# A decoder step with 32 experts: the router of the last token tile fed from x before its LayerNorm

## What was changed

The logits of a normalised row can be written as rstd * (x @ (g * W) - mean * sum(g * W)) + sum(b * W) + bias. For tile 1 the change uses this form. `wr_gain` and `wr_bias` are the router's weights times the gain and the bias of the LayerNorm; their sums over the features, and over the partitions by one product with ones (`("fold",)`), give two rows of 32 numbers, `wr_rows`. The gain and bias come as 16 more columns of a constant that is loaded anyway.

Each block of 256 columns of x of tile 1 is transposed as soon as VectorE has added its product to it (`turn_block`), and multiplied by `wr_gain` (`router_block`). The gather of tiles 2 and 0 is cut into pieces that stand between these. `route` for tile 1 makes the logits with two operations in place of one. VectorE does one half of the subtraction of tile 1's LayerNorm ahead of `route` and the rest behind it. The gather of tile 1 takes h and its one-hot in float32 (`last_gather`, `oh1`), eight products in place of sixteen; the two-part split of tile 1 stands later on VectorE, ahead of the gate weights. The token count stands behind the first unit of expert 0. The products without a reader are 5 and 2 in place of 2, 2, 6 and 2.

```diff
--- before.py
+++ after.py
@@ -65,8 +65,8 @@
-            + [("ht", 2, 0), ("ht", 2, 1), ("lg", 2), ("out", 0, 1), ("ht", 0, 0), ("ht", 0, 1), ("out", 1, 1), ("rk", 2)]
-            + [("lg", 0), ("out", 2, 1), ("rk", 0), ("out", 3, 1), ("ht", 1, 0), ("ht", 1, 1), ("lg", 1)]
+            + [("fold",), ("ht", 2, 0), ("ht", 2, 1), ("lg", 2), ("out", 0, 1), ("ht", 0, 0), ("ht", 0, 1), ("out", 1, 1)]
+            + [("rk", 2), ("lg", 0), ("xb", 0), ("out", 2, 1), ("rk", 0), ("xb", 1), ("out", 3, 1), ("xb", 2), ("lg", 1), ("xb", 3)]
...
+OH1 = WRT + 256
+FOLD = BB + 1088
...
+            def turn_block(j):
+
+                pe.wait_ge(freed(("out", j, 1)), NO[("out", j, 1)] // 8 + 1)
+                o = claim(("xb", j))
+                for c in range(2):
+                    f0 = j * 256 + c * 128
+                    last = nc.tensor.transpose(o[:, c * 128:(c + 1) * 128], xr[:, 1, f0:f0 + 128], ident)
+                last.then_inc(full(("xb", j))[0], 1)
+
+            def router_block(j):
+
+                pe.wait_ge(xb_ready, j + 1)
+                for c in range(2 * j, 2 * j + 2):
+                    last = mm(bank(("lg", 1))[:, 0:NE], ot[:, c, 128:256], wr_gain[:, c, :], start=c == 0, stop=c == KC - 1)
+                return last
...
-            def first_gather(tiles, half, first):
-
-                for c in range(4 * half, 4 * half + 4):
+            def first_gather(tiles, chunks):
+
+                for c in chunks:
                     for t in tiles:
                         for a in range(2):
-                            last = mm(ex[6 + half][:, (c % 4) * 128:(c % 4 + 1) * 128], h_parts[a][t][:, c * 128:(c + 1) * 128],
-                                      onehot[:, 0, t, :], start=first and t == tiles[0] and a == 0 and c % 4 == 0,
-                                      stop=not first and a == 1, skip_group_check=True)
-                return last
+                            mm(ex[6 + c // 4][:, (c % 4) * 128:(c % 4 + 1) * 128], h_parts[a][t][:, c * 128:(c + 1) * 128],
+                               onehot[:, 0, t, :], start=t == tiles[0] and a == 0 and c % 4 == 0,
+                               stop=False, skip_group_check=True)
+
+            def last_gather(half):
+
+                for c in range(4 * half, 4 * half + 4):
+                    last = mm(ex[6 + half][:, (c % 4) * 128:(c % 4 + 1) * 128], hrow[:, 1, c * 128:(c + 1) * 128], oh1,
+                              start=False, stop=True, skip_group_check=True)
+                last.then_inc(gathered, 1)
...
@@ -929,6 +962,10 @@
             samples_times("out", 1, ga)
             for j in range(4):
                 tokens_times("out", j, 0, ga)
+            pe.wait_ge(fold_ready, 1)
+            o = claim(("fold",))
+            mm(o[:, 0:2 * NE], cst("ones"), wr_sums.rearrange("p a e -> p (a e)"), start=True, stop=True)\
+                .then_inc(full(("fold",))[0], 1)
             turn_h(2, 1)
             router(2, 2)
             tokens_times("out", 0, 1, ga)
@@ -936,31 +973,36 @@
             tokens_times("out", 1, 1, ga)
             ranks(2, 2)
             router(0, 4)
+            turn_block(0)
             tokens_times("out", 2, 1, ga)
             ranks(0, 3)
+            turn_block(1)
             tokens_times("out", 3, 1, ga)
+            turn_block(2)
+            claim(("lg", 1))
+            router_block(0)
+            router_block(1)
             released(6)
-            released(7)
             pe.wait_ge(rows_zero, 1)
             pe.wait_ge(onehot_early, 1)
             pe.wait_ge(parts_ready, 2)
-            for half in range(2):
-                first_gather(ORDER[:2], half, True)
+            turn_block(3)
+            first_gather(ORDER[:2], range(0, 2))
+            router_block(2)
+            router_block(3).then_inc(full(("lg", 1))[0], 1)
+            first_gather(ORDER[:2], range(2, 4))
+            released(7)
+            first_gather(ORDER[:2], range(4, 8))
+            ranks(1, 4)
             spare = claim(("gwt",))
-            keep_clock(2)
-            turn_h(1, 5)
-            keep_clock(6)
+            keep_clock(5)
+
+            def count_tokens():
+
+                o = claim(("cnt",))
+                for t, (t0, n) in enumerate(TILES):
+                    last = mm(o[0:1, 0:NE], cst("ones", p=n, n=1), msk[0:n, t, :], start=t == 0, stop=t == 2)
+                last.then_inc(full(("cnt",))[0], 1)
...
@@ -1106,8 +1148,10 @@
                     pe.wait_ge(yb_used, 6)
                     pe.wait_ge(ident_ready, 1)
                     pe.wait_ge(gw_step, 2)
+                    pe.wait_ge(onehot_ready, 1)
                     turn_slots(0)
                     pe.wait_ge(onehot_ready, 2)
+                    pe.wait_ge(parts_ready, 3)
                     gather_pair(1)
...
-            pe.wait_ge(onehot_ready, 1)
-            pe.wait_ge(parts_ready, 3)
-            for half in range(2):
-                first_gather(ORDER[2:], half, False).then_inc(gathered, 1)
+            pe.wait_ge(oh1_ready, 1)
+            pe.wait_ge(h_ready, 5)
+            last_gather(0)
+            last_gather(1)
+            keep_clock(2)
             released(0)
             released(1)
-            expert_up(units(True, 0), 0, gathers=1)
+            expert_up(units(True, 0), 0, gathers=1, between=[count_tokens], after=(0,))
...
-            for i, t in enumerate(ORDER):
+            for i, t in enumerate(ORDER[:2]):
                 n = TILES[t][1]
                 act.wait_ge(var_ready, i + 1)
                 A(rstd[0:n], mv[0:n, 1:2], ACT.Sqrt, bias=eps_ln[0:n]).then_inc(std_ready, 1)
@@ -1367,6 +1412,14 @@
                 act.wait_ge(ht_ready, 2 * i + 2)
                 for half in range(2):
                     act.sem_inc(freed(("ht", t, half)), 1)
+            for j in range(4):
+                act.wait_ge(*full(("xb", j)))
+                A(ot[:, 2 * j:2 * j + 2, 128:256], bank(("xb", j))[:, 0:256].rearrange("p (c n) -> p c n", n=128), ACT.Copy)\
+                    .then_inc(xb_ready, 1)
+                act.wait_ge(xb_ready, j + 1)
+                act.sem_inc(freed(("xb", j)), 1)
+            act.wait_ge(var_ready, 3)
+            A(rstd, mv[:, 1:2], ACT.Sqrt, bias=eps_ln).then_inc(std_ready, 1)
...
-                link(V.tensor_tensor(lg[0:n, t, :], bank(("lg", t))[0:n, 0:NE], brt[0:n], ALU.add))
+                if t == 1:
+                    link(V.scalar_tensor_tensor(lg[:, 1, :], wr_rows[:, 0, :], mv[:, 0:1], bank(("lg", 1))[:, 0:NE],
+                                                ALU.mult, ALU.add))
+                    link(V.scalar_tensor_tensor(lg[:, 1, :], lg[:, 1, :], rstd, wr_rows[:, 1, :], ALU.mult, ALU.add))
+                else:
+                    link(V.tensor_tensor(lg[0:n, t, :], bank(("lg", t))[0:n, 0:NE], brt[0:n], ALU.add))
...
             dve.wait_ge(ln1_in, 32)
+            V.tensor_tensor(wr_gain, wrt, cols[:, 26:34].unsqueeze(2).broadcast_to([128, KC, NE]), ALU.mult)
+            link(V.tensor_tensor(wr_bias, wrt, cols[:, 34:42].unsqueeze(2).broadcast_to([128, KC, NE]), ALU.mult))
+            V.tensor_reduce(wr_sums[:, 0, :], wr_gain.rearrange("p c e -> p e c"), mybir.AxisListType.X, ALU.add)
+            V.tensor_reduce(wr_sums[:, 1, :], wr_bias.rearrange("p c e -> p e c"), mybir.AxisListType.X, ALU.add)\
+                .then_inc(fold_ready, 1)
...
             link(centred(xr[0:NS, 2, :], hrow[0:NS, 2, :], NS, 1, ln1[0], rstd[0:NS]))
             scaled(hrow[0:NS, 2, :], NS, rstd[0:NS], ln1[1], h_ready)
             split_h(0, 2)
+            dve.wait_ge(*full(("fold",)))
+            V.tensor_scalar(wr_rows[:, 0, :], bank(("fold",))[:, 0:NE], -1.0, None, ALU.mult)
+            V.tensor_tensor(wr_rows[:, 1, :], bank(("fold",))[:, NE:2 * NE], brt, ALU.add).then_inc(fold_done, 1)
+            dve.wait_ge(fold_done, 1)
+            dve.sem_inc(freed(("fold",)), 1)
...
-                link(centred(xr[:, t, :], hrow[:, t, :], 128, t + 2, ln1[0], rstd))
-                scaled(hrow[:, t, :], 128, rstd, ln1[1], h_ready)
-                split_h(t + 1, t)
+                if t == 0:
+                    link(centred(xr[:, t, :], hrow[:, t, :], 128, t + 2, ln1[0], rstd))
+                    scaled(hrow[:, t, :], 128, rstd, ln1[1], h_ready)
+                    split_h(t + 1, t)
+            dve.wait_ge(ln_step, normed[0])
+            V.bn_aggr(mv, st6).then_inc(var_ready, 1)
+            dve.wait_ge(var_ready, 3)
+            V.scalar_tensor_tensor(hrow[:, 1, 0:512], xr[:, 1, 0:512], mv[:, 0:1], ln1[0][:, 0:512], ALU.subtract, ALU.mult)
+            dve.wait_ge(std_ready, 3)
+            link(V.reciprocal(rstd, rstd))
             route(2, 1)
-            first_onehot(1).then_inc(onehot_ready, 1)
+            link(V.scalar_tensor_tensor(hrow[:, 1, 512:], xr[:, 1, 512:], mv[:, 0:1], ln1[0][:, 512:], ALU.subtract, ALU.mult))
+            for half in range(2):
+                part = hrow[:, 1, half * 512:(half + 1) * 512]
```

(13 more changed lines are left out.)

30 lines of the change are left out of this document (16 added, 14 removed).

## The computation

```python
mix, s_new, buf_new = _mixer(x, s0, buf0, *mix_w)
h = _layer_norm(DEEPNORM_ALPHA * x + mix, ln1_g, ln1_b)
f = _moe(h.reshape(B * L, D), *moe_w).reshape(B, L, D)
y = _layer_norm(DEEPNORM_ALPHA * h + f, ln2_g, ln2_b)
```

```python
y = (xf - mu) * lax.rsqrt(var + LN_EPS) * g + b          # LayerNorm of one row
logits = (x2 @ w_router) + b_router                       # 320 x 32
top_v, top_i = lax.top_k(logits, TOP_K)                   # 4 experts for each token
gate_w = jax.nn.softmax(top_v, axis=-1)
```

## Baseline

| | us |
|---|---|
| median of 3 runs | 1266.03 |
| the three runs | 1265.71, 1266.03, 1268.53 |
| the profiled execution, its own time | 1269.73 |
| its span, first to last instruction | 1268.0 |

### Profiler output for the unedited kernel

One profiled execution on the slowest core, in us unless ns is written; L12 is line 12 of the kernel. 1 busy time (PEld: TensorE's weight loads), 2 busy tenths in 40 slices (PEclk: granted clock), 3 DMA queues, 4 the chain that ended last, 5 costly groups with the idle time before them and its releaser, 6 DMA issues.

```text
span 1268.0 us, 15570 instructions
## 1 busy us (share of the span) xinstructions
PE 1162.3 (92%) x6265; PEld 640.4 (50%) x6265; DVE 467.2 (37%) x796; ACT 248.4 (20%) x407; POOL 27.5 (2%) x44
## 2 busy tenths in 40 slices
PE   6999999999999999998898899989898988898884
PEld 6999999998543433433343234334333423343331
DVE  4575666665533232322222231223222222322135
ACT  4544344420211111111111111111111101110112
POOL 0000100100000000000000000000000000000001
PEclk9999999999899999999999999999999999999997
DMA  9526444692499999999999999999999999999993
GB/s 380 204 101 241 137 170 158 230 365 83 167 428 423 428 427 427 426 428 427 428 428 428 427 428 428 428 427 428 429 427 427 428 429 427 427 428 428 427 424 132
DMA packets 37945, 454.50 MB, mean 358 GB/s; under 512 B 4461, under 2 KB 4589, under 8 KB 9096
## 3 DMA queue, kind: packets, MB, share of 16 engines
q1 hardware_dynamic: 33744, 439.62, 83.0%
q0 software_dynamic: 4160, 14.29, 3.3%
HBM read 447.70 MB, written 6.31 MB: 358 GB/s over the span
## 4 chain that ended last, share of the span: by engine, by line
DMA 51%; PE 44%; DVE 3%; ACT 1%; issue 1%; SPq 0%; DVEq 0%; ACTq 0%
DMA ring<-in_w_gu 31%; DMA ring<-in_w_down 19%; PE bank L1009 13%; PE bank L706 12%; PE bank L1037 6%; PE bank L774 3%; PE bank L749 2%; PE bank L1061 1%; PE bank L982 1%; PE bank L833 1%; PE bank L820 1%; DMA ring<-in_w_mix 1%; PE bank L761 1%; DVE arena L1626 1%; PE bank L823 1%
## 5 line engine op out<-in xcount | busy, mean ns | idle before, releaser
L1009 PE MATMUL bank<-ring,arena 128*64 128x512 f32 x1504 | 339.8, 599 | 44.0 <-DMA ring<-in_w_gu 44.0
L1009 PEld LDWEIGHTS bank<-ring,arena 128*64 128x64 f32 x1504 | 103.7, 137 | 258.7 <-issue 182.8
L1037 PE MATMUL bank<-ring,arena 128*64 128x512 f32 x784 | 178.7, 598 | 18.0 <-DMA ring<-in_w_down 17.7
L706 PE MATMUL bank<-arena_r,ring_r 128*128 128x320 f32 x848 | 182.3, 316 | 0.0
L1865 DVE SCALAR_TENSOR_TENSOR arena_r<-bank,arena,arena_r 64x512 fp32r<-64x512 f32 x62 | 46.4, 749 | 289.5 <-ACT arena_r L1408 289.0
L706 PEld LDWEIGHTS bank<-arena_r,ring_r 128*128 128x128 f32 x848 | 138.7, 188 | 0.6 <-issue 0.4
L1828 DVE COPY arena<-bank 128x512 f32<-128x512 f32 x32 | 22.1, 692 | 290.6 <-PE bank L1009 290.6
L1009 PE MATMUL bank<-arena 128*64 128x512 f32 x528 | 119.8, 596 | 7.7 <-DMA arena<-in_w_gu 7.4
L1037 PEld LDWEIGHTS bank<-ring,arena 128*64 128x64 f32 x784 | 54.1, 136 | 121.9 <-issue 99.3
L1396 ACT ACTIVATE arena<-bank 128x512 f32<-128x512 f32 x32 | 19.1, 598 | 423.4 <-PE bank L1009 423.4
L1499 DVE TENSOR_TENSOR ring_r<-ring,ring_r 128x1024 fp32r<-128x1024 f32 x56 | 67.8, 1224 | 56.5 <-ACT ring_r L1225 56.3
(11 more groups left out here) (258 smaller groups left out, 957.8 us busy)
## 6 DMA issues: line engine op xcount, KB each, us to landing
ring<-in_w_gu SPq DMA_DIRECT2D x94, 2048.0 KB, 35.0
ring<-in_w_down SPq DMA_DIRECT2D x48, 2048.0 KB, 35.1
arena<-in_w_gu SPq DMA_DIRECT2D x33, 2048.0 KB, 35.2
ring<-in_w_mix SPq DMA_DIRECT2D x32, 1024.0 KB, 5.2
arena<-in_w_down SPq DMA_DIRECT2D x15, 2048.0 KB, 35.1
arena<-in_state_gla POOLq DMA_DIRECT2D x4, 1024.0 KB, 6.8
out<-arena POOLq DMA_DIRECT2D x4, 1024.0 KB, 5.6
alone<-in_w_gu SPq DMA_DIRECT2D x1, 2048.0 KB, 9.3
```

Source lines behind the costliest of these rows:

```text
L706: last = mm(o[:, 0:NT], w[a][:, c, f0:f0 + 128], rhs[b][:, c, :], start=c == 0 and a + b == 0, stop=c == chunks - 1 and a == 1)
L1009: last = mm(ex[i][side * CAP:(side + 1) * CAP, :], xgt[:, 2 * j + c, block * CAP:(block + 1) * CAP], w[:, c, i * D + side * 512:i * D + (s ...
L1037: last = mm(out[side * CAP:(side + 1) * CAP, :], actt[:, 4 * j + c, :], w[:, c, side * 512:(side + 1) * 512], start=j == 0 and c == 0, sto ...
```

## A guess before measuring

The prediction took the queue of expert weight loads as the bound, its end being the restart plus a constant. Median 1266.03 less 0.75 of work gave 1265.3, the profiled execution 1265.6; it took 1265.4, range 1261.5 to 1269.0 including two rivals.

## Measured

New time over old: 0.9985, so close to no change.

| | before | after |
|---|---|---|
| median of 20 runs each | 1266.17 us (1265.47 to 1270.37) | 1264.75 us (1263.78 to 1267.86) |
| ratio | | 0.9985, 95% interval 0.9979 to 0.9992 |
| profiled execution, own time | 1269.73 | 1263.78 |
| its span | 1268.0 | 1262.1 |

The kernel is 1.4 us faster, less than the 0.2% that a measurement of a few runs tells from no change, and with twenty runs of each its interval leaves out 1. The page of the profile after shows the same long stretch at 427 GB/s; in the slice ahead of it 226 GB/s stand where 167 stood, since the hole is shorter.

A forecast was written before the change was run, and what follows sets the result against it.

The forecast's parts named there:

- within 0.2%: Outcome of the whole kernel not told from no change, between 1263.5 and 1268.6 us; chance 0.59.
- The bound: Queue of expert weight loads from 340.57 on: 900.1 us to the last landing, then a tail of 27.3 us.
- the restart: SyncE's issue of the next load, waiting for expert 0's second unit; forecast to move from 340.57 to 336.5.
- The fold's place: Fold product behind tile 0's output products delays VectorE's additions and TensorE; with transposed blocks, 1.75 us later, bounds 0.8 to 2.9.
- T: End of the last output product on TensorE, 316.24 before; forecast 318.0.
- From T to the expert: Router, ranks and tile 1's gather up to the first expert product: T + 11.05, where it was T + 14.57.
- Behind it: Expert 0's first two units: the token count between them adds 0.3 us, bounds 0.1 and 0.75.
- The sum of the work: Restart earlier by 0.75 us through work alone, out of 4.1 us in all.
- The clock: Fall before expert 0's first unit costs 3.35 us, in some executions of before only; full in the changed kernel's stretch.
- The first: Rival: the clock falls in every execution of before, so the median loses 4.1 us, to 1261.9; chance 0.20.
- The second: Rival: the clock falls in the changed kernel behind T, costing 3.35 us, to 1268.8; chance 0.17.
- The third: Rival: VectorE's delay before T or a slower float32 gather eats the 0.75, giving 1266.5 to 1267.5; chance 0.16.

The follow-up runs named there:

- fold_early: Changed kernel with the fold's product on TensorE ahead of tile 0's four output products, not behind them; median 1263.81 us, ratio 0.9982 to the kernel before.
- before_look1: Kernel before, with one two-column copy of slot weights in place of two copies, run again for another trace; traced execution 1266.05 us.
- before_again: Kernel before, with one two-column ScalarE copy of slot weights in place of two copies; median 1268.37 us, ratio 1.0008.
- no_fillers: Changed kernel without the 5 and the 2 products that nobody reads; median 1266.09 us, ratio 0.9996 to the kernel before.
- route_last: Changed kernel with VectorE doing tile 1's whole LayerNorm ahead of the routing decision; median 1266.72 us, ratio 1.0001 to the kernel before.
- two_parts: Changed kernel with tile 1 gathered from two float32r parts as before, its split ahead of its ranks; median 1269.84 us, ratio 1.0023 to the kernel before.
- before_look2: Kernel before, with one two-column copy of slot weights in place of two copies, run once more for a further trace; traced execution 1268.56 us.

## Review

### Why the prediction was right, and where its terms were off

The forecast was 1265.4, the measured median 1264.75, inside its range; the case "within 0.2%" came true, in its faster half. The number came closer than the working behind it: the gain of work was forecast at half its size, and both are small beside 1265. The trace's next load came at 334.68 and not at 336.5, but 1.14 of these 1.8 us lie ahead of tile 0's last output product (294.81 and 295.95), where the executions scatter.

- **The bound.** Right: 927.4 us from the restart to the end in both kernels, 927.4 to 927.9 in all traces; they differ by up to 8.9 us ahead of it.
- **The fold's place.** The mechanism was right: VectorE waits, adds four products in a row, TensorE waits for tile 0. T moved by 1.40 and not 1.75: 0.26 for the fold's product (forecast 0.3), 0.79 for what the waits cost, which is what fold_early gives back (0.95 with the late mask), and 0.35 for the two transposed blocks, which is what stays in fold_early (0.5). One reading was wrong without weight in the sum: in the kernel before, not only the last addition of tile 0 waited for TensorE, but also the third, at 292.60, for 2.19 us.
- **From T to the expert.** Forecast T + 11.05, measured T + 10.55. The logits came at T + 3.1 and not 3.5: half of a router product takes 0.8 to 0.9 on the path, not 1.0. VectorE was last before the gather, as said, and the gather with the two fillers took 2.45, as forecast (324.60 to 327.05). Five fillers took 1.39; the forecast's 1.1 does not follow from its own row (1.62 for six gives 1.35). That cost nothing, as they stand in the wait.
- **Behind it.** The token count costs 0.5 between the expert's start and the load (7.63, and 7.12 in before_look1), forecast 0.3.
- **The sum of the work.** Forecast 0.75, measured 1.51. The bounds held it; the term of T and the term behind T were each too pessimistic by 0.35 and 0.5, and the comparison value of before, T + 13.8, is T + 13.97 in the trace without a fall; the count took 0.2 back.
- **The clock.** Right that it falls in some executions of before only, and that its price there is 3.2 us when the fall is long (forecast 3.35). Wrong that the times lie in two places by that one cause: a short fall costs 1.6, and a fall at 36 us costs 1.5 in the mixer. The profiled execution of before happened to hold the long one. In the changed kernel both traces are at full clock from T to the second unit, as forecast.
- **The Trainium skill.** "TensorE: Matmul & The Clock Gate", section "What's actually happening", has the number of slow matmuls at the start vary between runs of the same kernel. Four traces of the kernel before show such a scatter in the middle of the kernel: no fall, a short one and a long one behind T (0.86 and 0.72 over 326 to 338), and one in the mixer (0.57 from 36 to 40).
- **The rivals.** The first (the fall in every execution) is out by before_look1. The second (a fall in the changed kernel's stretch) did not decide: both its traces have the clock full, though a transposed block and router products stand right behind T, and the 4 of 20 runs above 1267.0 have no trace that says why. But it was near: without the fillers, with a wait of 0.81 for the mask, or with one of 2.27 for the split, the clock fell in the one trace taken of each. The third (the 0.75 eaten) is out.

### What to carry to other kernels

Where a saturated queue of loads restarts at one instruction, price an edit by the distance to that instruction, in traces of the same kernel with and without a fall of the clock, and not by the executions' times. An operation that is hidden in one order (the split here) can be worth its whole length in the next, so try parts of a change alone and taken out. A wait of TensorE that costs nothing by itself can cost by the clock: fill it with work that has to be done anyway, as the token count here, before filling it with products that nobody reads. But a fall does not need a wait: the one at 36 us came behind products of 16 partitions, with TensorE busy throughout. And the mean clock of a whole execution does not tell where it fell, nor whether that cost anything.

### What the runs showed of the hardware

- The clock fell to half in five of these traces between 325 and 338 us, in a short fall (0.86, 0.86 and 0.88 over 326 to 338 us: before_again, no_fillers, route_last) or a long one (0.72: before, two_parts), and in two at 36 us (0.57 and 0.58 over 36 to 40: before_look2, two_parts). The price is what dense products then take more: 1.6 and 3.2 us behind T in the kernel before. At 1150 us it fell in the trace of the changed kernel and cost nothing.
- A float32 product of 128 columns stands in the trace as two passes, 0.127 us each (16 in 2.03 to 2.05), and a float32r product as one of 0.124 (16 in 1.98): the eight float32 products take as long as the sixteen they replace.
- Two executions of the changed kernel differed by 1.6 us in the time to tile 0's last output product (294.81 and 296.44), with the clock full in both.
